# Gated recurrence: scaling of queries and keys on VectorE alone, keys copied by ScalarE, diagonal as two products

## The diff under test

GpSimd's loop goes. VectorE does the key multiplications between its query multiplications, 15 operations for each unit and direction where it did 8. ScalarE copies the turned keys out of PSUM, ahead of the exponentials of the same unit, where VectorE did. The sum of the two keys goes with its tiles, and TensorE makes the diagonal as two accumulated products, one for each direction's keys, where it made one from the sum.

```diff
@@ -1580,7 +1580,6 @@
     Sh = [[take(512) for _ in range(2)] for _ in range(2)]
     E = [take(1024).rearrange("p (l t) -> p l t", l=8) for _ in range(2)]
     kT2 = take(2 * P).rearrange("p (d t) -> p d t", d=2)
-    ksum = take(P)
     att = take(P)
     kd = [E[d].rearrange("p l t -> p (l t)")[:, 0:512] for d in range(2)]
     vh_c = flat(qh).rearrange("p (n c) -> p n c", n=2)
@@ -1846,10 +1845,10 @@
     second = [take(1024).rearrange("p (l t) -> p l t", l=8) for _ in range(2)]
     Es = [E, second]
     kTs = [kT2, take(2 * P).rearrange("p (d t) -> p d t", d=2)]
-    ksums, atts = [ksum, take(P)], [att, take(P)]
+    atts = [att, take(P)]
     HG_UNITS = 2 * HH
-    k_turned, k_copied, k_summed, span_out, span_exp = (signal("k_turned"), signal("k_copied"), signal("k_summed"),
-                                                        signal("span_products"), signal("span_exp"))
+    k_turned, k_copied, span_out, span_exp = (signal("k_turned"), signal("k_copied"), signal("span_products"),
+                                              signal("span_exp"))
     diag_out, diag_done, q_scaled, k_scaled = signal("diagonals"), signal("diagonals_masked"), signal("levels_q"), signal("levels_k")
     level_out, level_put, o_out, o_copied = (signal("level_products"), signal("level_put"), signal("hg_products"),
                                              signal("hg_copied"))
@@ -1879,25 +1878,18 @@
             n, h, u, cols, b = place(unit)
             if unit >= 2:
                 act.wait_ge(o_out, unit - 1)
+            act.wait_ge(k_turned, unit + 1)
+            act.copy(kTs[u].rearrange("p d t -> p (d t)"), b[0][:, 0:256]).then_inc(k_copied, 1)
             for d in range(2):
                 Ef = Es[u][d].rearrange("p l t -> p (l t)")
                 for half in range(2):
                     act.wait_ge(span_out, 4 * unit + 2 * d + half + 1)
                     act.activation(Ef[:, half * 512:(half + 1) * 512], b[1 + half], ACT.Exp).then_inc(span_exp, 1)
 
-        def dve_keys(unit):
-            n, h, u, cols, b = place(unit)
-            dve.wait_ge(k_turned, unit + 1)
-            if unit >= 2:
-                dve.wait_ge(o_out, unit - 1)
-            dve.tensor_copy(kTs[u].rearrange("p d t -> p (d t)"), b[0][:, 0:256]).then_inc(k_copied, 1)
-            dve.wait_ge(k_copied, unit + 1)
-            dve.tensor_tensor(ksums[u], kTs[u][:, 0, :], kTs[u][:, 1, :], ADD).then_inc(k_summed, 1)
-
         def pe_diagonal(unit):
             n, h, u, cols, b = place(unit)
-            pe.wait_ge(k_summed, unit + 1)
-            mm(b[3][:, 0:P], ksums[u], qh[:, h, cols]).then_inc(diag_out, 1)
+            pe.wait_ge(k_copied, unit + 1)
+            product(b[3][:, 0:P], [(kTs[u][:, d, :], qh[:, h, cols]) for d in range(2)]).then_inc(diag_out, 1)
 
         def dve_diagonal(unit):
             n, h, u, cols, b = place(unit)
@@ -1915,17 +1907,13 @@
         def dve_scale(unit, d):
             n, h, u, cols, b = place(unit)
             tq = 1 - d
+            ts = d
             dve.wait_ge(span_exp, 4 * unit + 2 * d + 2)
+            dve.wait_ge(k_copied, unit + 1)
             for Ev, qv, kv in views(unit, d):
                 dve.tensor_tensor(Ev[:, :, tq, :], Ev[:, :, tq, :], qv[:, :, tq, :], MUL).then_inc(q_scaled, 1)
+                dve.tensor_tensor(Ev[:, :, ts, :], Ev[:, :, ts, :], kv[:, :, ts, :], MUL).then_inc(k_scaled, 1)
             dve.tensor_tensor(Es[u][d][:, 7, :], Es[u][d][:, 7, :], qh[:, h, cols], MUL).then_inc(q_scaled, 1)
-
-        def pool_scale(unit, d):
-            ts = d
-            pool.wait_ge(span_exp, 4 * unit + 2 * d + 2)
-            pool.wait_ge(k_copied, unit + 1)
-            for Ev, qv, kv in views(unit, d):
-                pool.tensor_tensor(Ev[:, :, ts, :], Ev[:, :, ts, :], kv[:, :, ts, :], MUL).then_inc(k_scaled, 1)
 
         def pe_levels(unit, d, scaled_):
             n, h, u, cols, b = place(unit)
@@ -2010,18 +1998,10 @@
                     elif stage == 4:
                         act_output(unit)
 
-        def on_pool():
-            for step in steps:
-                for stage, unit in step:
-                    if stage in (1, 2):
-                        pool_scale(unit, stage - 1)
-
         def on_dve():
             for step in steps:
                 for stage, unit in step:
-                    if stage == 0:
-                        dve_keys(unit)
-                    elif stage == 1:
+                    if stage == 1:
                         dve_diagonal(unit)
                         dve_scale(unit, 0)
                     elif stage == 2:
@@ -2032,7 +2012,6 @@
 
         on_pe()
         on_act()
-        on_pool()
         on_dve()
 
     recurrence()
```

## What the kernel has to compute

```python
def step(state, inp):
    qc, kc, vc, fc = inp
    cum = jnp.cumsum(fc, axis=2)
    diff = cum[:, :, :, None, :] - cum[:, :, None, :, :]
    decay = jnp.where(incl, jnp.exp(jnp.where(incl, diff, 0.0)), 0.0)
    attn = jnp.einsum('bhtd,bhsd,bhtsd->bhts', qc, kc, decay)
    o = jnp.einsum('bhtd,bhde->bhte', qc * jnp.exp(cum), state) + jnp.einsum('bhts,bhse->bhte', attn, vc)
    ...
```

## Where the time went without the edit

| what | value |
| --- | --- |
| median of 3 runs | 1926.25 us (1924.27 to 1926.33) |
| profiled execution, its own time | 1932.27 us |
| its span | 1930.3 us |
| mean granted clock of TensorE | 0.94 of full speed |
| PE busy | 1785.6 us (93%) |
| DVE busy | 1209.9 us (63%) |
| ACT busy | 592.6 us (31%) |
| POOL busy | 108.1 us (6%) |

### Its profile

One profiled execution on the slowest core, in us unless ns is written; L12 is line 12 of the kernel. 1 busy time (PEld: TensorE's weight loads), 2 busy tenths in 40 slices (PEclk: granted clock), 3 DMA queues, 4 the chain that ended last, 5 costly groups with the idle time before them and its releaser, 6 DMA issues. The chain is left out here.

```text
span 1930.3 us, 23895 instructions
## 1 busy us (share of the span) xinstructions
PE 1785.6 (93%) x9782; PEld 1499.7 (78%) x9782; DVE 1209.9 (63%) x1872; ACT 592.6 (31%) x724; POOL 108.1 (6%) x252
## 2 busy tenths in 40 slices
PE   7899998999999999999998789797989899999996
PEld 2667577999888799988987564697888788778885
DVE  1465855999746399883124777667573453498884
ACT  1121223333200233334253222200001443467672
POOL 0210000111010000000001410000000000000000
PEclk9886999999899899999799989899899799999998
DMA  9762005888655557760033001000000453498981
GB/s 395 256 264 109 1 1 196 299 316 318 243 207 229 196 219 290 275 241 1 1 131 131 1 1 66 1 1 1 1 1 1 176 217 131 160 371 325 345 340 50
DMA packets 39553, 313.90 MB, mean 163 GB/s; under 512 B 4384, under 2 KB 4384, under 8 KB 20896
## 3 DMA queue, kind: packets, MB, share of 16 engines
q1 hardware_dynamic: 20736, 243.35, 32.4%
q0 software_dynamic: 18720, 69.21, 9.9%
HBM read 311.50 MB, written 1.05 MB: 162 GB/s over the span
## 5 line engine op out<-in xcount | busy, mean ns | idle before, releaser
L151 PE MATMUL bank<-arena,ring 128*128 128x256 f32 (+2 forms) x1520 | 384.5, 415 | 14.0 <-PEq L224 4.8
L151 PEld LDWEIGHTS bank<-arena,ring 128*128 128x128 f32 x1520 | 288.8, 196 | 97.8 <-issue 51.0
L151 PE MATMUL bank<-arena 128*128 128x128 f32 (+5 forms) x2132 | 298.4, 304 | 44.7 <-DVE arena L1954 12.2
L151 PEld LDWEIGHTS bank<-arena 128*128 128x128 f32 (+3 forms) x2132 | 261.6, 198 | 67.0 <-DVE arena L1921 14.7
L151 PE MATMUL bank<-ffn_in_parts,gate_up_high 128*128 128x512 f32 x704 | 248.2, 395 | 0.0
L2824 DVE TENSOR_TENSOR expert_low<-ring,expert_high 128x2048 fp32r<-128x2048 f32 x96 | 215.4, 2286 | 45.9 <-ACT expert_high L2820 45.9
L151 PE MATMUL bank<-ffn_in_parts,ring_low 128*128 128x256 f32 x704 | 197.8, 281 | 0.0
L2820 ACT CAST expert_high<-ring 128x2048 fp32r<-128x2048 f32 x96 | 178.4, 1911 | 61.6 <-PE bank L151 57.6
L452 DVE SCALAR_TENSOR_TENSOR arena<-arena,silu_c 128x1024 f32<-128x1024 f32 x126 | 156.0, 1279 | 7.3 <-DMA arena<-back 7.3
L151 PEld LDWEIGHTS bank<-ffn_in_parts,gate_up_high 128*128 128x128 f32 x704 | 132.2, 188 | 27.8 <-issue 0.5
L151 PE MATMUL bank<-expert_high,slot_tokens_high 128*128 128x512 f32 x320 | 129.7, 405 | 9.0 <-DVE x L2992 6.0
(11 more groups left out here) (313 smaller groups left out, 2376.7 us busy)
## 6 DMA issues: line engine op xcount, KB each, us to landing
ring<-stream SPq DMA_DIRECT2D x43, 3072.0 KB, 10.9
ring<-moe SPq DMA_DIRECT2D x96, 1024.0 KB, 4.9
arena<-back POOLq DMA_DIRECT2D x128, 512.0 KB, 5.1
par<-params SPq DMA_DIRECT2D x1, 2818.0 KB, 17.4
ring<-stream SPq DMA_DIRECT2D x1, 2048.0 KB, 25.7
x<-xin SPq DMA_DIRECT2D x1, 1024.0 KB, 5.7
arena<-ctx SPq DMA_DIRECT2D x1, 1024.0 KB, 7.7
arena<-ctx POOLq DMA_DIRECT2D x1, 1024.0 KB, 5.4
```

The lines of the kernel that those rows point to most:

```text
L151: return pe.matmul(out_, lhsT, rhs, start=start, stop=stop, **kw)
```

## Expected

VectorE's chain was taken to pace the recurrence: +1.0 us of work and +0.3 us of waiting, +1.3 us for each of 8 units, +10.4 us in all. Predicted 1936.5 us, range 1931 to 1943 us.

## On the chip

Run time went up by 0.76%.

The changed kernel took 1942.49 us, median of 7 runs (1934.39 to 1944.21), against 1926.25 us before (1924.27 to 1928.91): a ratio of 1.0076, 95% interval 1.0059 to 1.0093. Timed a second time beside the kernel before on one chip it took 1940.03 us (1938.27 to 1941.79) against 1928.47 us (1924.85 to 1932.07), a ratio of 1.0061 (1.0045 to 1.0078). The profiled executions are not typical ones: that of the kernel before took 6.0 us more than its median, that of the changed kernel 3.1 us less.

What follows compares the result with a forecast made beforehand.

Steps and rivals of the forecast that it cites:

- the main mechanism: In the recurrence VectorE sets the pace; 14 key multiplications for each unit join its chain of scaling, waiting and puts.
- VectorE's net work: Recurrence, each unit: scaling grows from 2.4 to 4.1 us, copy and sum save 0.7 us, net +1.0 us.
- The waits: Recurrence, second wait for level products: copy and sum cost little there; without them it grows by perhaps 0.3 us each unit.
- ScalarE's copy and the second diagonal product: Recurrence: the copy runs while span products are made, the extra product lies under the puts; nothing for either.
- GpSimd's neighbourhood: Recurrence, query scaling on VectorE: seven multiplications take 1.45 us beside GpSimd and 1.03 us with it quiet.
- The strongest way to the other side: Recurrence: GpSimd slows the puts; 31.6 us a third less returns 10.5 us, ending near 1926 us; given little chance.

## Afterwards

### Why the prediction was right or wrong

The forecast was 1936.5 us, 10.2 us slower, with a range of 1931 to 1943 us. The direction and the main mechanism were right; the median was 1942.49 us, at the upper end. The forecast came from 1.3 us for each of the recurrence's 8 units (one head and one chunk each). Measured where both kernels have the full clock a unit takes 1.46 us more (11.62 against 10.16 us).

The main cause is the 112 key multiplications that VectorE took over in a chain where it sets the pace. VectorE scales, waits for TensorE's level products, puts them through masks into the attention matrix (the puts), scales again; there is no slack in that. With the key multiplications given back to GpSimd, and all else of the change left in, the kernel took 1929.03 us beside 1928.47 us for the kernel before; with them on VectorE it took 1940.03 us. With no engine doing them the recurrence fell from 104.3 us to 86.1 us, and VectorE's busy time by 15.2 us, 0.136 us for each.

Point by point:

- VectorE's net work. The prediction added 4.1 - 2.4 = 1.7 us for each of 8 units and took 0.7 us off for the copy and sum: 1.0 us for each, 8.0 us in all. Measured: VectorE busy 61.6 us before and 68.9 us after in the recurrence, 7.3 us more; in a unit at the full clock 0.80 us more. The term was a little too large. It took 14 multiplications as two rows of 1.03 us, 2.06 us, but a row of 14 takes 1.97 us. The pace from start to start is nearly the same in both, 0.135 us in the row of 14 and 0.137 us in a row of seven (an estimate: 1.03 less the last one's 0.21 us, over six), but two rows end twice.
- The waits. The prediction said that the copy and sum had cost little, standing in a wait for level products, and gave 0.3 us more waiting for each unit, 2.4 us. That they cost little was right, but this is the mis-sized term. At the full clock the wait in which they stood was 0.59 us with them, in the kernel before and in the one where VectorE scales the keys and keeps copy and sum, and 1.25 us without them: 0.66 us more. The reason given, that TensorE has its backlog done earlier, is not what the timeline shows: at this clock the puts start 1.25 us after the scaling ends, with copy and sum in between or with nothing, so all the time that they took there, 0.66 us from the end of the scaling to the end of the sum, turned into waiting. Over the whole recurrence, at clocks that differ, the wait before the puts went from 20.4 us to 24.2 us in one trace of the changed kernel and 23.2 us in another. With copy and sum left on VectorE the kernel took 1941.93 us instead of 1940.03 us, with intervals that overlap, less than their 5.6 us of work.
- The two errors, 0.2 us too much work and 0.36 us too little waiting in a unit, partly cancel. That the sum came so near is to that extent luck.
- The clock. The same wait was 1.25 us where the granted clock was 1.00 and 2.17 us where it was 0.50. The prediction had no term for it. Its mean in the recurrence was no lower after (0.90 and 0.92) than before (0.88), so it does not explain the loss; it makes the single traces differ.
- ScalarE's copy and the second diagonal product were given nothing, and cost nothing visible: both are in the kernel that took 1929.03 us beside 1928.47 us. That kernel also shows that taking copy and sum from VectorE gains nothing visible while GpSimd scales. The freed 5.6 us came back as 2.7 us more of scaling beside GpSimd and 3.3 us more waiting.
- GpSimd's neighbourhood. The prediction used 1.45 us beside it and 1.03 us alone for seven multiplications. GpSimd was at work for only the first 0.83 us of that row; beside it all the time seven take 1.92 us. What this costs depends on how much of the work meets. In the kernel before, VectorE's scaling was busy 23.9 us (19.3 and 4.6 us for the two widths) where it was 21.2 us without GpSimd, so GpSimd cost it 2.7 us, and the prediction had these inside its figure of 2.4 us for each unit: it did not go wrong there. With ScalarE copying the keys more of it meets, 26.6 us. With the key scaling left out, GpSimd's same work with results that nobody reads then lengthened the recurrence from 86.1 to 94.1 us. So against that kernel, with GpSimd scaling and the copy on ScalarE, VectorE's key multiplications cost 16.6 to 18.2 us and silencing GpSimd gives 7 to 8 us back.
- The strongest way to the other side was that the puts, too, had been slowed by GpSimd. They were busy 33.6 or 33.7 us in the recurrence with GpSimd working and without it, in every trace, and a row of seven took 2.38 us with GpSimd at work throughout (1082.85 us in the kernel before) as without: it fell, as forecast.

The Trainium skill, "SBUF — State Buffer", section "Who interferes with whom", says that a VectorE instruction with two inputs in SBUF contends with a GpSimd instruction that reads SBUF, and one with a single SBUF input, outside the modes that use both ports, does not. The traces agree: the multiplications (two inputs in SBUF) went from 1.03 to 1.92 us for seven, and the puts (product in PSUM, mask in SBUF) stayed at about 300 ns. The same page of the Trainium skill, section "Summary: rules for kernel authors", says that in such a case the second one to issue is blocked until the first finishes. Here the measurement differs: in one 4.10 us stretch of 14 GpSimd multiplications GpSimd kept its 0.29 us each, while seven of VectorE's passed in 1.81 us, 0.26 us each. If each had to wait for the whole of the other's, one of both would take about 0.43 us (0.29 + 0.14, an estimate from these rows).

The prediction's sum of 10.4 us stands against 11.7 us for eight units at the full clock, 11.6 us and 10.0 us in the two traces of the recurrence (104.3 and 102.7 less 92.7 us), and against 11.6 us between medians when both kernels ran on one chip. The first comparison of medians gave 16.2 us, some 5 us more. In seven traces of six kernels all of the span outside the recurrence took 1832.9 to 1838.2 us, in no order that follows the change (before 1837.6 us, changed 1833.1 and 1834.7 us). The stages ahead of the recurrence, which the change leaves alone, took 1033.0 to 1037.7 us in these traces, so differences of this size arise without it. What gave those 5 us is not shown; no trace puts them down to the change.

### What to carry to other kernels

Before work moves from an idle engine to one that paces a chain, add up the start-to-start time of the new instructions: here 112 of 0.136 us cost their full 15.2 us, though the engine was idle a third of the stretch, because that idle time was waiting inside the chain. Work that already stands in such a wait is nearly free there, and taking it away gains nearly nothing: the 0.66 us that copy and sum took came back as 0.66 us of waiting. When an engine is silenced, its neighbour gets back what it pays in the kernel as it stands, here 2.7 us of VectorE's work. What it could pay is read from one stretch in which both work throughout and one in which it is alone, and a change of order can bring that about: taking copy and sum off VectorE, with GpSimd still scaling, raised the 2.7 us to 5.4 us. And when single traces differ in the clock, compare one unit at the same clock in each before comparing totals.

### What the runs showed of the hardware that was not expected

GpSimd's multiplications slow VectorE's by three quarters or more while both run (1.81 us for seven against 1.03 us, 1.92 us where GpSimd was at work throughout; 0.42 us against 0.29 us for one of 128 columns), and are not slowed themselves (14 took 4.04 to 4.20 us in all cases, also where most of them ran with VectorE at its puts). VectorE's row of 14 alternating multiplications ran at 0.135 us each although each took 0.22 us by its own record, so the mean of such a group overstates what one costs by 1.6 times.
